# A two-layer attention and state-space kernel: single units between the two halves of a convolution block, turning in two pieces, modulation columns from partial sums

**Profile.** The page is one execution under the profiler, slowest core; times in us unless marked ns, Lnnn a source line. Parts: engine busy times, 40 slices in busy tenths (PEclk is TensorE's granted clock), DMA queues, the critical chain, the costliest instruction groups (busy, mean ns, idle before and its releaser), DMA issues.

```text
span 1151.5 us, 11913 instructions
## 1 busy us (share of the span) xinstructions
PE 1105.1 (96%) x4259; PEld 593.2 (52%) x4259; DVE 593.3 (52%) x1235; ACT 362.1 (31%) x838; POOL 176.5 (15%) x168
## 2 busy tenths in 40 slices
PE   5999999899999999999999999999999999999988
PEld 1765555455554444555544444444455555556654
DVE  0456566576746376666410216511346654446776
ACT  1522112244422345444300112112234434334440
POOL 0301000098632200000000003300011210000000
PEclk9899999999999999999999999999999999999999
DMA  9914240457653101001003040222021030200001
GB/s 351 332 3 147 77 147 1 146 194 246 214 197 129 55 1 56 1 1 55 1 0 128 0 159 1 73 73 73 1 73 46 28 109 1 74 1 1 1 1 73
DMA packets 47345, 94.16 MB, mean 82 GB/s; under 512 B 2886, under 2 KB 4711, under 8 KB 47287
## 3 DMA queue, kind: packets, MB, share of 16 engines
q1 hardware_dynamic: 43701, 84.56, 21.0%
q10 hardware_dynamic: 3330, 8.67, 2.0%
q0 software_dynamic: 256, 0.18, 0.4%
HBM read 91.17 MB, written 2.23 MB: 81 GB/s over the span
## 4 chain that ended last, share of the span: by engine, by line
PE 90%; DVE 4%; SPq 2%; DMA 1%; ACT 1%; issue 1%; POOL 0%; DVEq 0%; ACTq 0%; POOLq 0%
PE ps L741 48%; PE ps L1004 10%; PE ps L932 7%; PE ps L1040 4%; PE ps L1062 4%; PE ps L904 3%; PE ps L951 2%; PE ps L916 2%; PE ps L983 2%; PE ps L1052 2%; PE ps L973 2%; PE ps L758 2%; DVE pool_mem L1199 1%; DMA xs_all<-in_x_dram 1%; PE ps L783 1%
## 5 line engine op out<-in xcount | busy, mean ns | idle before, releaser
L741 PE MATMUL ps<-ring,hT 128*128 128x512 f32 x736 | 320.5, 593 | 1.0 <-DVE hT L1183 1.0
L741 PEld LDWEIGHTS ps<-ring,hT 128*128 128x128 f32 x736 | 138.0, 190 | 165.4 <-issue 164.2
L741 PE MATMUL ps<-hT,ring 128*128 128x512 f32 (+1 forms) x512 | 172.2, 495 | 7.9 <-DVE pool_mem L1199 7.9
L741 PEld LDWEIGHTS ps<-hT,ring 128*128 128x128 f32 x512 | 98.6, 195 | 75.1 <-issue 67.6
L1821 POOL TENSOR_SCALAR stat<-stat 128x8 f32<-128x8 f32 (+3 forms) x52 | 20.4, 392 | 752.9 <-DVE stat L1379 237.5
L932 PE MATMUL ps<-ring,hT 128*128 128x512 f32 x192 | 88.9, 594 | 0.8 <-DVE pool_mem L1434 0.8
L1411 DVE TENSOR_REDUCE stat<-ps 128x1 f32<-128x768 f32 x64 | 60.9, 952 | 52.4 <-PE ps L1040 52.2
L1004 PE MATMUL ps<-ring,hT 128*128 128x512 f32 x192 | 85.7, 593 | 1.6 <-DMA ring<-in_ev_w_out_dram 1.6
L1478 DVE TENSOR_TENSOR pool_mem<-ps,pool_mem 128x512 f32<-128x512 f32 x36 | 24.8, 688 | 92.1 <-PE ps L1004 87.0
L1822 POOL TENSOR_TENSOR stat<-stat 128x8 f32<-128x8 f32 (+3 forms) x52 | 66.1, 1271 | 4.3
L1199 DVE SCALAR_TENSOR_TENSOR pool_mem<-ps,halftap,pool_mem 128x254 f32<-128x254 f32 (+3 forms) x96 | 59.1, 616 | 3.4
(11 more groups left out here) (202 smaller groups left out, 1439.2 us busy)
## 6 DMA issues: line engine op xcount, KB each, us to landing
ring<-in_mod_w_dram SPq DMA_DIRECT2D x10, 2048.0 KB, 8.0
ring<-in_od_w_in_dram SPq DMA_DIRECT2D x8, 2048.0 KB, 8.0
ring<-in_ev_w_in_dram SPq DMA_DIRECT2D x7, 2048.0 KB, 9.0
pool_mem<-la_rows_dram SPq DMA_DIRECT2D x24, 512.0 KB, 6.6
ring<-in_ev_w_out_dram SPq DMA_DIRECT2D x4, 1536.0 KB, 6.5
ring<-in_od_w_out_dram SPq DMA_DIRECT2D x2, 2048.0 KB, 8.0
ring<-in_mod_w_dram ACTq DMA_DIRECT2D x1, 2048.0 KB, 9.1
pool_mem<-in_mod_w_dram SPq DMA_DIRECT2D x1, 2048.0 KB, 20.4
```

The source lines that it names most:

```text
L741: mm = pe.matmul(bank[:, 0:width], lhs_of(k), rhs_of(k), start=(k == 0), stop=(k == count - 1))
```

**Old kernel.**

| what | before |
|---|---|
| time, median of 3 runs | 1152.93 us (1152.9 to 1155.31) |
| profiled execution: its time, span | 1153.43 us, 1151.5 us |
| PE busy | 1105.1 us (96%) |
| DVE busy | 593.3 us (52%) |
| ACT busy | 362.1 us (31%) |
| POOL busy | 176.5 us (15%) |
| share of PE in the chain that ended last | 90% |

**Task.**

```python
for li in range(DEPTH):
    shift, scale, gate = jnp.split(jax.nn.silu(c) @ mod_w[li] + mod_b[li], 3, axis=-1)
    ...
    hx = rms_norm(x, norm_w[li]) * (1.0 + scale[:, None]) + shift[:, None]
    ...
    out_x, out_c = attn_ssd_layer(...) if li % 2 == 0 else diff_attn_layer(...)
    x = x + gate[:, None] * out_x
```

```python
xbc = jax.nn.silu(depthwise_conv(xbc, conv_w, conv_b)).astype(jnp.float32)
...
y = y.reshape(z.shape).astype(z.dtype) * jax.nn.silu(z)
return rms_norm(y, ssm_norm), h_f, h_b
...
att = att.reshape(ga.shape) * jax.nn.silu(ga)
return jnp.concatenate([att, y], axis=-1) @ w_out
```

**Patch.** In a convolution block the single units now stand between the two products, and the transposes of the block before stand behind the second one. `ytr 0` and `ytr 1` stand ahead of the third and the fourth part of the z unit that follows (ahead of the fourth and sixth part of an output unit). For the first layer's first four modulation slabs, the sum over partial sums and the turning to columns are one step: four small products with `pick` for each slab, into bank 6, in place of a `modsum` unit each and 16 transposes. Two tiles of x are loaded ahead of the k, v, dt weights. One slab of the output projection is loaded when its place has been read by half of its last unit. One unit of the second layer's output projection moves from the last pair of scores to behind it. A bank is now chosen in the order in which units begin, skipping banks that are held by a unit in parts.

```diff
+HALF_READ = ("opart", 0, T_ORDER[-1], O_PARTS // 2 - 1)
...
     st = [("params", 0)]
-    st += [("mod", 0, 0), ("mod", 0, 1), ("modsum", 0, 0), ("mod", 0, 2), ("modsum", 0, 1), ("mod", 0, 3)]
-    st += [("modsum", 0, 2), ("modsum", 0, 3), ("modcol", 0), ("norm", 0, 0), ("norm", 0, 1), ("trt", 0)]
+    st += [("mod", 0, 0), ("mod", 0, 1), ("modpick", 0), ("mod", 0, 2), ("modpick", 1), ("mod", 0, 3)]
+    st += [("modpick", 2), ("modpick", 3), ("modcol", 0), ("norm", 0, 0), ("norm", 0, 1), ("trt", 0)]
     for t in range(2, NT + 2):
...
-        st += [("xbc", f, 1), ("xbc", f, 0)]
-        if n >= 1 and conv_order[n - 1] not in (10, 11):
-            st.append(("xtr", conv_order[n - 1]))
+        st.append(("xbc", f, 1))
...
             st.append(("modsum",) + early[n - 1])
+        if 5 <= n < 5 + NT:
+            st.append(("diag", n - 5))
+        st.append(("xbc", f, 0))
+        if n >= 1 and conv_order[n - 1] not in (10, 11):
+            st.append(("xtr", conv_order[n - 1]))
         if n == 4:
             st += [("ex", 0), ("ex", 1)]
...
-        if 5 <= n < 5 + NT:
-            st.append(("diag", n - 5))
...
-            parts[1].append(late.pop(0))
-            parts[3] += late
-            late = []
+            for j in range(1, 4):
+                parts[j].insert(0, late.pop(0))
...
-                parts[1].append(late.pop(0))
-                parts[-1] += late
-                late = []
+                for j in (1, 3, 5):
+                    parts[j].insert(0, late.pop(0))
...
-        now = [fill.pop(0) for _ in range(1 + (n in (1, 2, 3, 9, 31)))]
+        now = [fill.pop(0) for _ in range(1 + (n in (1, 2, 3, 9)))]
...
-UNITS = [s for s in STAGES if s[0] in UNIT_STAGES]
+UNITS = [s for s in STAGES if s[0] in UNIT_STAGES and s != ("modcol", 0)]
...
-UNIT_BANK, UNIT_TURN = [], []
-_last, _turns = [-2, -1, -3], [0, 0, 0]
-for _n in range(len(UNITS)):
-    _b = min(range(3 if _n in THREE_BANKS else 2), key=lambda b: _last[b])
-    UNIT_BANK.append(_b)
-    UNIT_TURN.append(_turns[_b])
-    _last[_b] = _n
-    _turns[_b] += 1
+
+
+def unit_banks():
+
+    bank, turn = [None] * len(UNITS), [None] * len(UNITS)
+    last, turns, held = [-2, -1, -3], [0, 0, 0], set()
+    for n, s in enumerate(STAGES):
+        u = {"zpart": ("z",), "opart": ("out0",)}.get(s[0], (s[0],)) + (s[1:3] if s[0] in ("zpart", "opart") else s[1:])
+        if u not in UNIT:
+            continue
+        m = UNIT[u]
+        if bank[m] is None:
+            bank[m] = min((b for b in range(3 if m in THREE_BANKS else 2) if b not in held), key=lambda b: last[b])
+            turn[m] = turns[bank[m]]
+            turns[bank[m]] += 1
+            last[bank[m]] = n
+            held.add(bank[m])
+        if s == u:
+            held.remove(bank[m])
+    return bank, turn
+
+
+UNIT_BANK, UNIT_TURN = unit_banks()
...
+            def load_tile(t):
+                src = x_in[t * P:(t + 1) * P, :] if t < NX else ctx_in[(t - NX) * P:(t - NX + 1) * P, :]
+                sp.dma_start(xin[:, t, :], src).then_inc(x_in_s[t], 16)
+
             for part in range(1, 4):
                 load_slab(SLAB_NO[("mod", 0, part)])
+            for t in range(2):
+                load_tile(t)
             load_slab(SLAB_NO[("kvdt",)])
-            for t in range(NT):
-                src = x_in[t * P:(t + 1) * P, :] if t < NX else ctx_in[(t - NX) * P:(t - NX + 1) * P, :]
-                sp.dma_start(xin[:, t, :], src).then_inc(x_in_s[t], 16)
+            for t in range(2, NT):
+                load_tile(t)
...
+                if stage == HALF_READ:
+                    sp.wait_ge(half_read, 1)
+                    load_slab(HALF_SLAB)
                 for n in FREED.get(UNIT.get(stage), []):
+                    if n == HALF_SLAB:
+                        continue
...
+                elif kind == "modpick":
+                    wait_done(pe, ("mod", 0) + a)
+                    for j in range(4):
+                        col = 2 * (4 * a[0] + j)
+                        mm = pe.matmul(ps[:, 6, col:col + 2], mod_part0[:, a[0] % 2, j * P:(j + 1) * P], pick,
+                                       start=(col == 0), stop=True, skip_group_check=True)
+                    mm.then_inc(pick_ready, 1)
...
-                    wait_done_upto(dve, ("xbc", f, 0))
+                    for part in (1, 0):
+                        wait_done(dve, ("xbc", f, part))
```

More of the change, by code:

```diff
@@ L343 @@
     LANDED.append(_landed[_p])
+HALF_SLAB = SLAB_NO[("out0", 1, 1)]
+assert PLACE[HALF_SLAB] == PLACE[SLAB_NO[("out0", 0, 0)]]
 def ordinal(kinds):
@@ L481, in build @@
         mod_blk = carve(S0 + 4608, P)[0:32, :]
-        mod_rows0 = carve(S0, 2 * D)[0:2, :]
         edges_f32 = carve(2 * P, 2 * P)
@@ L547, in build @@
         tri_in, edge_in, row2_in, xt_ready = sem("tri_in"), sem("edge_in"), sem("row2_in"), sem("xt_ready")
+        half_read = sem("half_read")
+        pick_ready, modc_done = sem("pick_ready"), sem("modc_done")
         xt_done = [sem(f"xt_done{n}") for n in range(2)]
@@ L601, in wait_done @@
             eng.wait_ge(unit_done[UNIT_BANK[n]], UNIT_TURN[n] + 1)
[L603 to L606, removed]
         def bank_of(stage):
@@ L790, in _ @@
                 elif kind == "modcol":
[L791 to L798, removed]
+                    if a[0] == 1:
                         pe.wait_ge(mod_rows, 16)
@@ L1007, in _ @@
                         mm.then_inc(unit_ready, 1)
+                    elif stage == HALF_READ:
+                        mm.then_inc(half_read, 1)
                 elif kind in ("k1", "v1", "q1", "g1"):
@@ L1145, in _ @@
                     layer = a[0]
-                    wait_unit(dve, stage)
                     cols = mod_cols.rearrange("p (r n) -> p r n", r=2)
-                    V.tensor_tensor(cols, bank_of(stage)[:, 0:32].rearrange(
-                                        "p (n r) -> p r n" if layer == 0 else "p (r n) -> p r n", r=2),
-                                    vec1[:, ROW_MODB + 16 * layer:ROW_MODB + 16 * (layer + 1)].unsqueeze(1)
-                                    .to_broadcast([P, 2, 16]), ALU.add).then_inc(done_sem(stage), 1)
-                    wait_done(dve, stage)
+                    if layer == 0:
+                        dve.wait_ge(pick_ready, 4)
+                        sums = ps[:, 6, 0:32].rearrange("p (n r) -> p r n", r=2)
+                    else:
+                        wait_unit(dve, stage)
+                        sums = bank_of(stage)[:, 0:32].rearrange("p (r n) -> p r n", r=2)
+                    V.tensor_tensor(cols, sums,
+                                    vec1[:, ROW_MODB + 16 * layer:ROW_MODB + 16 * (layer + 1)].unsqueeze(1)
+                                    .to_broadcast([P, 2, 16]), ALU.add).then_inc(
+                                        modc_done if layer == 0 else done_sem(stage), 1)
+                    if layer == 0:
+                        dve.wait_ge(modc_done, 1)
+                    else:
+                        wait_done(dve, stage)
                     gains = gain_cols.rearrange("p (r n) -> p r n", r=2)
@@ L1227, in _ @@
                         V.tensor_copy(edges[:, P:3 * P], edges_f32).then_inc(edges_ready, 1)
-                        wait_done_upto(dve, ("kvdt", NT - 1))
+                        for t in range(NT):
+                            wait_done(dve, ("kvdt", t))
                         raw4 = dt_raw.rearrange("p (t d h) -> p d t h", t=NT, d=2)
@@ L1546, in _ @@
                     if (layer, s) in MOD_ON_CHIP and s >= 2:
-                        wait_unit(act, ("modsum", layer, s - 2))
+                        act.wait_ge(pick_ready, s - 1)
                     A.copy(part_of(stage), bank_of(stage)).then_inc(done_sem(stage), 1)
@@ L1551, in _ @@
                     wait_unit(act, stage)
[L1552 to L1555, removed]
                     A.copy(mod_part[0:2, :], bank_of(stage)[0:2, :]).then_inc(done_sem(stage), 1)
@@ L1602, in _ @@
                     n = at(*stage) - 1
-                    wait_done_upto(act, ("xbc", f, 0))
+                    for part in (1, 0):
+                        wait_done(act, ("xbc", f, part))
                     if n >= 2:
@@ L1664, in _ @@
                     if n >= back:
-                        wait_done_upto(act, GATES[n - back])
+                        wait_done(act, GATES[n - back])
                     A.activation(dst, bank_of(stage)[:, 0:count], ACT.Tanh, scale=0.5).then_inc(gate_tanh, 1)
```

**Forecast.** The prediction took TensorE to bound the kernel and summed 1152.9 + 4.2 (convolution) + 1.5 (turning) - 2.0 (start) - 1.6 (slab) - 0.4 (tail) to about 1154.6 us, range 1148 to 1160 us.

**Effect.** Run time went up by 0.52%.

The changed kernel takes 1159.7 us (median of six runs, 1157.95 to 1161.35) against 1153.31 us (six runs, 1152.9 to 1155.31) of the kernel before: a ratio of 1.0052, with a 95% interval of 1.0039 to 1.0065. Timed a second time on another occasion the ratio was 1.0045 (1.0031 to 1.0059). It is slower by about half a per cent. The profiled execution took 1157.95 us, with a span of 1156.1 us; that is 4.6 us more span than before.

A forecast was written before the change was run, and what follows sets the result against it.

The forecast's parts named there:

- Both losses: Convolution blocks were to lose 4.2 us, and the turning of the gated output 1.5 us net.
- the largest gain: At the start, x loaded ahead of the k, v, dt weights was to gain 2.0 us.
- Convolution: Convolution blocks: four waits of the 512-token product, 11.6 us for 7.9 us, lose 3.7 us, plus 0.5 us for the clock.
- The term for the clock: Convolution blocks: waits also lower TensorE's clock, counted as 0.5 us more lost.
- Turning: Gated output's second piece waits about 1.5 us for the first's read-out; five z units lose 2 us, an output unit returns 0.5.
- Start: x lands ahead of the k, v, dt weights, so the turning of x starts about 2 us earlier.
- Slab: Output projection: the wait of 1.6 us for a weight slab goes.
- tail: End of the kernel: a gain of about 0.4 us.
- The strongest way to the other side: Convolution blocks: moved units cover VectorE's taps and SiLU, the 7.9 us go, time 1145 us; faster by over 0.2% had chance 0.26.

**Why the prediction was right in direction and too small.**

Forecast was 1154.6 us, 1.7 us slower than before; measured was 1159.7 us, inside the range of 1148 to 1160 us by only 0.3 us, and 6.4 us above the 1153.3 us measured beside it. Both losses were too small in the forecast (by 1.6 us and 2.5 us) and the largest gain too large (by 0.7 us), so the misses add up on one side.

**The main cause.** Two re-orderings each make TensorE wait for VectorE's read-out of a bank, and VectorE does the read-out late because of what stands ahead of it in its own order. With both put back and the rest of the change kept the kernel took 1148.5 us, 0.9950 of the kernel before; with both in it took 1159.7 us, 1.0052. With the convolution's order alone put back it took 1154.9 us, with the turning alone put back 1155.4 us: each by itself makes the rest of the change come out even.

**Convolution: the mechanism was right, the cost of the clock was too small.** The prediction was that in four blocks (third, sixth, seventh and last, counting from zero) the 512-token product would take the bank of its own block's 256-token product, and wait for those taps 2.4 to 3.6 us each, 11.6 us in place of 7.9 us. The profile shows 2.29, 1.97, 2.88 and 3.60 us in these blocks and two short waits, 11.2 us in all. The reason given, four units over three banks, holds for three of the four. The last block, with the longest wait, has three units, but only two banks are in turn by then, with the same effect. When the SiLU was put behind the short product, with TensorE's order unchanged, the waits fell to 5.3 us and the time to 1150.2 us, which shows that it is the place of the taps in VectorE's order.

The term for the clock failed: 0.5 us was counted. In four profiles with the new order the stretch of the convolution blocks took 175.1 to 177.0 us (mean 176.1), in three with the old order 169.8 to 171.5 us (mean 170.4). That is 5.8 us, where the prediction's term was 4.2 us in all. The waits are 3.3 us of it. About 1.9 us are products at the lower clock: one takes 8.6 to 8.8 us behind a wait in place of 7.1 us, or 12.24 us in place of 10.56 us with a short product in the same group, so some 1.7 us more. (The prediction set 12.24 us against 10.32 us; behind a wait at full clock the same group takes 10.56 us.) There were two, two, three and three of them with the new order, two, one and one with the old. The granted clock over the first 2.3 to 3.4 us of those looked at was 0.50 to 0.71, and 1.00 over the others. The last 0.5 us is in all four profiles; 0.15 us of it is a new short wait for ScalarE, and where the rest lies stays open. As many as three slow products or as few as two came in executions with the same waits, so this term is in part chance, and seven profiles are few for its size.

The Trainium skill says in "PSUM — Partial Sum Buffer", under "Engine vs sequencer instructions", that the queues of ScalarE and VectorE are strict FIFO. The trace agrees: VectorE was idle for 0.96 us ahead of the SiLU, waiting for the tanh, while the finished 256-token product stood in its bank.

**Turning: the mechanism was right, the size was too small by more than half.** The prediction had about 0.4 us lost in each of five z units, 2 us, less 0.5 us in an output unit. The stretch of scores grew by 3.95 us, and by 4.0 us in each of three other profiles with this order (128.3 to 128.4 us against 124.4 us). The wait for the read-out was sized nearly right: 1.5 us was forecast, and it is 1.45 us in the unit shown and 1.6 us in the mean of five. Over the five units the waits grew by 2.8 us (8.1 for 5.3 us), and the 0.5 us in the output unit came back as forecast. The step that failed is that the sum put the stretch behind a z unit, from one pair of score products to the next, at nothing. It is longer by 0.33 us (8.14 for 7.80 us in one unit, 8.78 for 8.45 us in the next two), by which five units make 1.7 us. With no turning piece left between the end of the z unit and the next scores, ScalarE's square of the gated y (1.06 us) stands ahead of its copy of turned probabilities, and TensorE's next turning waits for that. With the read-out moved ahead of the normalisations the 8.1 us of waits vanished and the time was 1150.9 us, yet the stretch kept about 2.3 us more than the old one would have without its waits. That these 2.3 us are ScalarE's order is read from the trace; no run moved the square alone.

**Start: a good half of the forecast.** 2.0 us were expected from loading x earlier; the turning of x ended 1.1 us earlier in the first profile, and 1.3 us earlier in the mean of seven profiles with the new start (53.81 to 57.04, mean 55.30, against 56.59 in the one profile of before). The step that failed is one that the prediction left unsaid, that the last modulation product would keep its 1.93 us. With x loaded early, the turning waits for what follows that product: its copy on ScalarE, which comes ahead of ScalarE's square of x, or the products that form the modulation columns. In two of the seven the product took 1.92 and 1.93 us, and the turning began at 30.80 and 30.86 us, 2.0 to 2.1 us ahead of the 32.90 us before, as forecast. In the other five it took 3.0 to 3.6 us:

```profile
25.35 3.64 PE L807 MATMUL ps<-pool_mem,silu_wide 128*32 128x512 f32 x16
```

The record of the granted clock shows 1.00 over this product of 3.64 us, so why it took longer stays open.

**Slab: right; tail: half of the forecast.** Forecast 1.6 us and 0.4 us, measured 1.8 us (79.16 against 80.98 us, the wait gone) and 0.2 us.

**The sum.** With the measured sizes, 5.8 + 4.0 - 1.3 - 1.8 - 0.2 gives 6.5 us, against 6.4 us timed. The strongest way to the other side, that the moved units would cover VectorE's taps and SiLU, did not happen: 11.2 us of waits stayed.

**What stays open.** The kernel with both orders put back was timed 5.2 us faster than the kernel before, while its start, slab and tail account for some 3.4 us (1.4, 1.8 and 0.2). The rest fits the convolution stretch of its profile, which is 1.7 us shorter at equal waits because one product fewer ran at the lower clock. One profile of the kernel before does not tell whether that is usual. Nor was ScalarE's square moved alone, so the 0.33 us behind each z unit have a cause that is read and not tested.

**What to carry to other kernels.**

When work is moved between two products to hide a wait, count anew which bank each product gets: with four units over three banks, or three over two, the last takes the bank of the first of its own block and waits for its read-out. Then follow the engine that reads the bank in its own order, with everything it waits for itself; moving the read-out ahead of the SiLU or of the normalisations took 1159.7 us to 1150.2 and 1150.9 us here without touching TensorE's order. And look at what a piece that is taken away used to cover: by the trace, the turning behind a z unit had covered ScalarE's square.

**What the runs showed of the hardware that was not expected.**

The same wait does not always cost the same. After an idle stretch of 1.97 us ahead of the same product, one execution of the same kernel needed 7.11 us for it and another 8.80 us; with 2.88 us ahead, a product took 8.59 us with the granted clock at 0.50, the 1.2 GHz level, in its first 2.28 us. A longer wait is not always followed by a slower product either: behind 2.29 us, in an earlier block, the products ran at full speed in all four profiles with this order, with the granted clock at 1.00 in the two looked at. The Trainium skill, in "TensorE: Matmul & The Clock Gate" under "Part 1: The HAM clock gate (the "warmup" mystery)", has a default state that is throttled to 1.2 GHz and is released by activity, with a point of change that varies from run to run. The 0.50 after an idle stretch and the spread of 7.11 to 8.80 us agree with that; the products of 3.64 us at the start, with 1.00 recorded, are not shown to be the same thing.
